# Gate matmuls of the first chunk moved from the mixing stage into the last attention iteration

**Trace summary.** One profiled execution on the slowest core, in us unless ns is written; L12 is line 12 of the kernel. 1 busy time (PEld: TensorE's weight loads), 2 busy tenths in 40 slices (PEclk: granted clock), 3 DMA queues, 4 the chain that ended last, 5 costly groups with the idle time before them and its releaser, 6 DMA issues.

```text
span 1262.8 us, 20699 instructions; the slowest of 8 cores (1254.3 to 1262.8 us)
## 1 busy us (share of the span) xinstructions
PE 1161.1 (92%) x7496; PEld 601.2 (48%) x7496; DVE 695.0 (55%) x980; ACT 389.1 (31%) x516; POOL 318.5 (25%) x337
## 2 busy tenths in 40 slices
PE   4799889898999954799999999999999999999997
PEld 3564364555575543444444444444444444444443
DVE  5797957687867579732254645472521352153125
ACT  4562343344432243532215153332021111101110
POOL 4203644355554332122215253330000000000000
PEclk9899999998999955899999999999999999999999
DMA  9936989996768962797225328675264136216102
GB/s 160 174 120 153 123 162 122 130 158 79 99 87 118 133 226 70 210 220 243 101 100 201 132 95 300 222 247 188 84 250 151 49 137 228 103 67 233 35 17 84
DMA packets 49442, 183.48 MB, mean 145 GB/s; under 512 B 5728, under 2 KB 20832, under 8 KB 39904
## 3 DMA queue, kind: packets, MB, share of 16 engines
q0 software_dynamic: 12544, 58.23, 28.7%
q1 hardware_dynamic: 36224, 120.78, 28.3%
q10 hardware_dynamic: 576, 3.15, 0.7%
HBM read 192.68 MB, written 57.66 MB: 198 GB/s over the span
## 4 chain that ended last, share of the span: by engine, by line
PE 80%; DVE 8%; issue 5%; DMA 3%; ACT 3%; POOL 0%; DVEq 0%; ACTq 0%; POOLq 0%; SPq 0%
PE ps L1121 24%; PE ps L1142 12%; PE ps L823 9%; PE ps L1046 9%; PE ps L874 7%; PE ps L1088 4%; PE ps L841 3%; PE ps L929 2%; PE ps L1056 2%; PE ps L1061 2%; DVE BM L415 2%; PE ps L860 2%; PE ps L1031 2%; DMA xin<-x 1%; DMA WB<-w_qkv 1%
## 5 line engine op out<-in xcount | busy, mean ns | idle before, releaser
L1121 PE MATMUL ps<-xT,WF 128*128 128x512 bf16 x1408 | 304.7, 379 | 0.0
L1121 PEld LDWEIGHTS ps<-xT,WF 128*128 128x128 bf16 x1408 | 137.7, 98 | 165.6
L823 PE MATMUL ps<-xT,WB 128*128 128x512 bf16 x768 | 180.7, 382 | 10.3 <-DVE RC L350 5.0
L744 DVE TENSOR_TENSOR AT<-ps,SG 128x512 bf16<-128x512 f32 x88 | 60.9, 692 | 209.1 <-PE ps L1121 204.2
L1142 PE MATMUL ps<-Wdn,AT 128*128 128x512 bf16 x704 | 152.6, 379 | 0.0
L1446 POOL TENSOR_SCALAR_AFFINE_SELECT PB<-PB 128x512 bf16<-128x512 bf16 x150 | 102.2, 701 | 122.1 <-ACT PB L1186 122.1
L1186 ACT ACTIVATE PB<-ps 128x1024 bf16<-128x1024 f32 (+1 forms) x96 | 80.2, 835 | 136.6 <-PE ps L841 135.3
L1346 ACT ACTIVATE SG<-ps 128x512 f32<-128x512 f32 x88 | 52.6, 598 | 225.5 <-PE ps L1121 221.9
L1046 PE MATMUL ps<-xT,WG 128*128 128x512 bf16 x512 | 115.7, 379 | 0.0
L823 PEld LDWEIGHTS ps<-xT,WB 128*128 128x128 bf16 x768 | 70.8, 98 | 91.5 <-issue 19.8
L1142 PEld LDWEIGHTS ps<-Wdn,AT 128*128 128x128 bf16 x704 | 68.8, 98 | 83.1 <-issue 0.2
(11 more groups left out here) (158 smaller groups left out, 1353.6 us busy)
## 6 DMA issues: line engine op xcount, KB each, us to landing
WF<-ffb SPq DMA_DIRECT2D x44, 1024.0 KB, 8.1
WG<-gtb SPq DMA_DIRECT2D x24, 512.0 KB, 3.5
ffb<-w_ff POOLq DMA_DIRECT2D x11, 1024.0 KB, 43.5
hscr<-HT POOLq DMA_DIRECT2D x16, 512.0 KB, 5.1
XJ<-hscr SPq DMA_DIRECT2D x16, 512.0 KB, 4.2
WB<-w_qkv POOLq DMA_DIRECT2D x5, 1536.0 KB, 14.8
out<-PRE SPq DMA_DIRECT2D x15, 512.0 KB, 2.7
XJ<-x POOLq DMA_DIRECT2D x14, 512.0 KB, 3.5
```

The source lines that it names most:

```text
L744: e.tensor_tensor(out=AT[:, f, :], in0=PS[1 + 2 * (f % 2)], in1=SG[:], op=ALU.mult).then_inc(v_at, 1)
L823: ins = e.matmul(PS[bank], lhsT=WB[it % 2][:, kt, off:off + 128], rhs=xT[:, kt, tc * 512:(tc + 1) * 512], start=(kt == 0), stop=(kt == NKT ...
L1121: ins = e.matmul(PS[2 * (f % 2) + which], lhsT=WF[kk % NWS][:, kt, which, (f % 2) * 128:(f % 2) * 128 + 128], rhs=xT[:, kt, qt * 512:(qt + ...
```

**Old kernel.**

| | us |
|---|---|
| median of 3 runs | 1266.87 (1265.21 to 1267.38) |
| profiled execution, its own time | 1264.71 |
| its span, slowest core (core 5) | 1262.8 |
| TensorE busy | 1161.1 (92%) |
| VectorE busy | 695.0 (55%) |
| ScalarE busy | 389.1 (31%) |
| GpSimd busy | 318.5 (25%) |

**Task.**

```python
proj = x @ w_in                       # q, k, v, state space input u, gate_logits (2 x 1024)
gate_logits = proj[..., 3 * QKV_WIDTH + SSM_WIDTH:].reshape(bsz, s, N_BRANCH, D_MODEL)
...                                   # y_attn: attention of three dilation groups, then w_attn_br
...                                   # y_ssm: state space, GELU, GLU, then w_ssm_br
gates = sigmoid(gate_logits + b_gate)
mixed = gates[..., 0, :] * y_attn + gates[..., 1, :] * y_ssm
h = layer_norm(DN_ALPHA * x + mixed @ w_out)
x = layer_norm(DN_ALPHA * h + (silu(h @ w_ff_gate) * (h @ w_ff_up)) @ w_ff_down)
```

**Patch.** The 16 gate sums of token chunk 0 are computed in iteration 5, one behind the values of each block (`gate_unit(e, bi)`), into bank 7. ScalarE copies each to SBUF, and it is stored to DRAM (`glog`) as float32; the mixing of chunk 0 loads them (`GL`) and has no gate matmuls. The two sums of the first channel block of chunk 1 (n = 8) are computed behind `chunk_outputs(0)` and `chunk_outputs(1)`, and stay in banks 4 and 5. The gate weights are now cast DRAM to DRAM in iteration 4, where the down projection's copies were; those are issued in the mixing stage. The loads of the state space's kernels go to GpSimd's queue, at blocks 4, 8 and 13. Some buffers share memory in a new way, hence the new waits.

```diff
@@ dve: norm_mul, y_out
+        if (hq, m) == (1, 6):
+            e.wait_ge(p_gate, 18)
...
     def y_out(e, q):
+        if q == 0:
+            e.wait_ge(p_gate, 17)
@@ pe_program
+                if it == 5:
+                    gate_unit(e, bi)
         values(e, 5, 15)
         for q in range(4):
             chunk_outputs(e, q)
             if q:
                 turn_outputs(e, q - 1)
+            if q < 2:
+                gate_unit(e, 16 + q)
@@ 
+    def gate_unit(e, u):
+        e.wait_ge(d_gh[u % 3], 16 * (u // 3 + 1))
+        if u >= 16:
+            e.wait_ge(v_acc, 79 + u)
+        elif u:
+            e.wait_ge(a_gst, u)
+        else:
+            e.wait_ge(a_vev, 48)
+        tc = u // 16
+        for kt in range(NKT):
+            ins = e.matmul(PS[u - 12 if tc else 7], lhsT=GH[u % 3][:, kt, :], rhs=xT[:, kt, tc * 512:(tc + 1) * 512],
+                           start=(kt == 0), stop=(kt == NKT - 1))
+        ins.then_inc(p_gate, 1)
@@ turn_outputs
+        if q == 0:
+            e.wait_ge(a_gst, 16)
@@ mixing
-                if n < 8:
-                    e.wait_ge(d_wgf[n % NWG], 16 * (n // NWG + 1))
-                else:
-                    e.wait_ge(d_wg[n % NWG], 16 * (n // NWG - (1 if n % NWG < 2 else 0)))
-                for br in range(2):
+                if n > 8:
+                    e.wait_ge(d_wg[n % NWG], 16 * ((n - 8) // NWG + (0 if n % NWG == 2 else 1)))
+                for br in range(2 if n > 8 else 0):
@@ act_program
+                if it == 5 and bi:
+                    gate_out(e, bi - 1)
...
+        gate_out(e, 15)
@@
+    def gate_out(e, u):
+        e.wait_ge(p_gate, u + 1)
+        if u == 0:
+            e.wait_ge(g_q, 48)
+        if u >= 2:
+            e.wait_ge(d_gst[u % 2], 16 * (u // 2))
+        e.activation(out=GS[u % 2][:], in_=PS[7], func=AF.Copy).then_inc(a_gst, 1)
@@ gelu
+            if q == 0 and bank == 0:
+                for i in range(2):
+                    e.wait_ge(d_gst[i], 128)
@@ act_mix
-                    e.activation(out=GT[br][n % 2][:], in_=PS[4 + br], func=AF.Sigmoid,
+                    e.activation(out=GT[br][n % 2][:], in_=PS[4 + br] if tc else GL[n % NWG][:, br, :], func=AF.Sigmoid,
@@ GpSimd: copies, the last iteration's loads, mixing
-                e.dma_start(out=fdb[:, 0:11, :], in_=w_fd_d[:, 0:11, :]).then_inc(d_cd, 16)
-                e.dma_start(out=fdb[:, 11:22, :], in_=w_fd_d[:, 11:22, :]).then_inc(d_cd, 16)
+                for n in range(0, 8, 2):
+                    e.dma_start(out=gtb[n:n + 2], in_=w_gate_d[n:n + 2]).then_inc(d_cg, 16)
...
+                if it == 5 and bi in (4, 8, 13):
+                    load_kernels(e, (4, 8, 13).index(bi))
...
-        for n in range(6):
-            load_wg(n)
...
+                if n == 5:
+                    e.dma_start(out=fdb[:, 0:11, :], in_=w_fd_d[:, 0:11, :]).then_inc(d_cd, 16)
+                if n == 18:
+                    e.dma_start(out=fdb[:, 11:22, :], in_=w_fd_d[:, 11:22, :]).then_inc(d_cd, 16)
@@ sp_program
+        def load_gh(u):
+            if u >= 3:
+                e.wait_ge(p_gate, u - 2)
+            e.dma_start(out=GH[u % 3][:], in_=gtb[u // 2 % 8, :, u % 2, :, :]).then_inc(d_gh[u % 3], 16)
...
+        def store_gate_sum(u):
+            e.wait_ge(a_gst, u + 1)
+            e.dma_start(out=glog[u // 2, :, u % 2, :], in_=GS[u % 2][:]).then_inc(d_gst[u % 2], 16)
...
+        def load_gate_sums(n):
+            if n >= NWG:
+                e.wait_ge(a_gate, 2 * (n - NWG) + 2)
+            e.dma_start(out=GL[n % NWG][:], in_=glog[n]).then_inc(d_gl[n % NWG], 16)
```

More of the change, by code:

```diff
@@ L58, in build_program @@
     w_u_d = din("w_u", [128, NKT, 512])
-    w_gate_d = din("w_gate", [8, 128, NKT, 2, 128])
+    w_gate_d = din("w_gate", [8, 128, 2, NKT, 128])
     ident_d = din("ident", [128, 128])
@@ L79, in build_program @@
     escr = nc.dram_tensor("escr", [4, 128, 3, 512], F32, kind="Internal").ap()
-    gtb = nc.dram_tensor("gtb", [8, 128, NKT, 2, 128], BF16, kind="Internal").ap()
+    gtb = nc.dram_tensor("gtb", [8, 128, 2, NKT, 128], BF16, kind="Internal").ap()
+    glog = nc.dram_tensor("glog", [8, 128, 2, 512], F32, kind="Internal").ap()
     ffb = nc.dram_tensor("ffb", [11, 128, NKT, 2, 256], BF16, kind="Internal").ap()
@@ L178, in build_program @@
     MX = [at("MX%d" % i, A0 + o, [128, 8, 512], BF16) for i, o in enumerate((18432, 22016))]
-    WG = [at("WG%d" % i, A0 + o, [128, NKT, 2, 128], BF16)
-          for i, o in enumerate((20480, 36352, 37376, 9216, 10240, 11264))]
+    WG, GL = ([at("%s%d" % (nm, i), A0 + o, shape, dt) for i, o in enumerate((20480, 36352, 37376, 9216, 10240, 11264))]
+              for nm, shape, dt in (("WG", [128, 2, NKT, 128], BF16), ("GL", [128, 2, 512], F32)))
+    GH = [at("GH%d" % i, A0 + o, [128, NKT, 128], BF16) for i, o in enumerate((7168, 7680, 3584))]
+    GS = [at("GS%d" % i, A0 + 18432 + 512 * i, [128, 512], F32) for i in range(2)]
     NWG = 6
@@ L221, in build_program @@
     d_kx = sem("d_kx")
-    d_w1, d_ul, d_mb, d_eq = sems("d_w1", 2), sems("d_ul", 4), sems("d_mb", 3), sems("d_eq", 2)
+    d_w1, d_ul, d_mb, d_eq = sems("d_w1", 2), sems("d_ul", 4), sems("d_mb", 4), sems("d_eq", 2)
     d_wgl, d_wbr, d_wg, d_wo = sem("d_wgl"), sem("d_wbr"), sems("d_wg", NWG), sem("d_wo")
-    d_wgf, d_gs = sems("d_wgf", NWG), sems("d_gs", NWG)
+    d_gh, d_cg, d_gst, d_gl = sems("d_gh", 3), sem("d_cg"), sems("d_gst", 2), sems("d_gl", NWG)
+    a_gst = sem("a_gst")
     d_cf, d_cd, d_cb = sem("d_cf"), sem("d_cd"), sem("d_cb")
@@ L979, in chunk_outputs @@
         scb = SCB[q % 3]
-        e.wait_ge(d_mb[q % 3], 16 * (q // 3 + 1))
+        e.wait_ge(d_mb[q], 16)
         e.wait_ge(v_gen, V["hp", 2 * q + 1])
@@ L1035, in mixing @@
                 n = tc * 8 + dt
-                if n < 8:
-                    e.wait_ge(d_wgf[n % NWG], 16 * (n // NWG + 1))
-                else:
-                    e.wait_ge(d_wg[n % NWG], 16 * (n // NWG - (1 if n % NWG < 2 else 0)))
-                for br in range(2):
+                if n > 8:
+                    e.wait_ge(d_wg[n % NWG], 16 * ((n - 8) // NWG + (0 if n % NWG == 2 else 1)))
+                for br in range(2 if n > 8 else 0):
                     if tc >= 3 and dt == 0:
                         e.wait_ge(v_ht, 4 * (tc - 2))
-                    if 2 * n + br >= 2:
-                        e.wait_ge(a_gate, 2 * n + br - 1)
+                    e.wait_ge(a_gate, 2 * n + br - 1)
                     for kt in range(NKT):
-                        ins = e.matmul(PS[4 + br], lhsT=WG[n % NWG][:, kt, br, :], rhs=xT[:, kt, csl],
+                        ins = e.matmul(PS[4 + br], lhsT=WG[n % NWG][:, br, kt, :], rhs=xT[:, kt, csl],
                                        start=(kt == 0), stop=(kt == NKT - 1))
@@ L1324, in act_mix @@
                 for br in range(2):
-                    e.wait_ge(p_gate, 2 * n + br + 1)
+                    if tc:
+                        e.wait_ge(p_gate, 2 * n + br + 1)
+                    else:
+                        e.wait_ge(d_gl[n % NWG], 16 * (n // NWG + 1))
                     if n >= 2:
                         e.wait_ge(v_ms, n - 1)
-                    e.activation(out=GT[br][n % 2][:], in_=PS[4 + br], func=AF.Sigmoid,
+                    e.activation(out=GT[br][n % 2][:], in_=PS[4 + br] if tc else GL[n % NWG][:, br, :], func=AF.Sigmoid,
                                  bias=bgate[:, br * 8 + dt:br * 8 + dt + 1]).then_inc(a_gate, 1)
@@ L1432, in pool_program, with load_kernels @@
         pool_mix(e)
+    def load_kernels(e, q):
+        if q == 0:
+            e.wait_ge(p_qk, 80)
+        elif q == 1:
+            e.wait_ge(p_pv, 80)
+        elif q == 2:
+            e.wait_ge(v_gen, V["hp", 5])
+        e.dma_start(out=SCB[q % 3][:], in_=mscr[q, :, 2:5, :]).then_inc(d_mb[q], 16)
     def rope_add(e, it, c):
@@ L1492, in pool_mix @@
                     ln_shift(e, tc - 2, dt - 3)
-                if n < 2:
-                    load_wg(6 + n)
                 if n == 2:
@@ L1575, in load_input_map @@
             e.dma_start(out=W1[q % 2][:], in_=mscr[q, :, 1, :]).then_inc(d_w1[q % 2], 16)
-        def load_kernels(q):
-            e.dma_start(out=SCB[q % 3][:], in_=mscr[q, :, 2:5, :]).then_inc(d_mb[q % 3], 16)
         e.wait_ge(p_v, 40)
@@ L1585, in sp_program @@
         load_phases(1)
+        def load_gh(u):
+            if u >= 3:
+                e.wait_ge(p_gate, u - 2)
+            e.dma_start(out=GH[u % 3][:], in_=gtb[u // 2 % 8, :, u % 2, :, :]).then_inc(d_gh[u % 3], 16)
         e.wait_ge(p_v, 48)
         load_inputs(0)
+        e.wait_ge(d_cg, 64)
+        for u in range(3):
+            load_gh(u)
         load_input_map(1)
         load_inputs(1)
[L1591 to L1602, removed]
+        def store_gate_sum(u):
+            e.wait_ge(a_gst, u + 1)
+            e.dma_start(out=glog[u // 2, :, u % 2, :], in_=GS[u % 2][:]).then_inc(d_gst[u % 2], 16)
+        for u in range(16):
+            store_gate_sum(u)
```

(47 more changed lines are left out.)

**Outcome.** Run time went up by 0.97%.

| | before | after |
|---|---|---|
| ratio of the times, 95% interval | | 1.0097 (1.0052 to 1.0143) |
| single runs, us | 1265.21 to 1267.38 | 1276.48, 1277.19, 1282.68 |
| profiled execution, its own time, us | 1264.71 | 1282.68 |
| its span, slowest core, us | 1262.8 (core 5) | 1281.1 (core 1) |
| mean granted clock of that core | 0.961 | 0.968 |

The predicted time was 1246.5 us. The profiled execution is the longest of the three.

The account below looks back on a forecast made before the run. VectorE was taken to set the pace between 450 and 510 us, TensorE in mixing. The terms, -31 + 1.5 + 6 + 5 - 2 = -20.5 us, gave 1246.5 us, between 1238 and 1257, chance of faster 0.92.

Parts of the forecast that it names:

- All 31.05 us of gate sums come off the path, less 1.5 us of handoffs: Mixing: 16 + 2 gate sums leave at 3.45 us a pair, -31.05 us; handoffs over eight blocks lose 1.5 us.
- Sixteen sums fit beside VectorE once the clock comes back: Iteration 5: sixteen sums, 27.6 us at full clock, fit beside VectorE (43 of 60 us); most of the clock returns.
- The forecast path to a slower kernel, a clock that stays at half: Iteration 5: 85 us of TensorE work in 60, about 6.5 us slower at 1273 us; chance of slower 0.06.
- Iteration 5 costs 6 us and the outputs 5 us more, a warmer clock gives 2 back: Iteration 5: delayed VectorE scan inputs, +6 us; outputs: two sums and a later first GELU, +5, clock recovery avoided, -2.
- The added traffic, 8 MB, falls where the queues carry 67 to 118 GB/s and costs nothing: Added traffic of 4 MB of weights and 4 MB of sums, where queues carry 67 to 118 GB/s: charged nothing.

**Why the prediction was wrong.**

**The main cause.** The change also moves two copies of the down projection's weights (DRAM to DRAM, float32 to bfloat16, 5.8 MB read and 2.9 MB written each) from iteration 4 into mixing, and the prediction never priced them. Moved alone, in the kernel before, they make it 34.2 us slower (ratio 1.0270, 1.0252 to 1.0288). With everything else of the change and without the copies the kernel is 21.0 us faster (1246.1 us, ratio 0.9834). The two add up to 13.2 us, and the whole change measured 12.3 us slower.

**How the copies cost.** The first one held the load of gate weights for 45.6 us, where the median had been 3.5 us, just where mixing had become the stage that eats them: TensorE idled 14.4 us and ran two pairs of sums at a lowered clock (0.78 on average from 600 to 630 us), 4.3 us more. Put back alone, this copy cost 17.6 us. The second held a store of normalised rows for 32.1 us; VectorE waited 16.6 us for the buffer, and the stretch from the first output projection to the feed-forward grew from 143.6 to 160.9 us. By difference it cost some 16 us.

**"All 31.05 us of gate sums come off the path, less 1.5 us of handoffs": right.** Without the copies, the mixing of chunks 0 and 1 went from 100.4 to 70.9 us, 29.5 us less where 29.55 was forecast. A gate-free block takes 1.73 us of TensorE, back to back, and TensorE waited 1.7 us there for VectorE's products where it had waited 0.4.

**"Sixteen sums fit beside VectorE once the clock comes back": right.** The granted clock between 450 and 510 us rose from 0.50 to between 0.83 and 0.94. The forecast path to a slower kernel, a clock that stays at half, did not happen.

**"Iteration 5 costs 6 us and the outputs 5 us more, a warmer clock gives 2 back": right within 2 us.** 9 us were forecast and 10.8 us measured without the copies: 7.5 us up to the first matmul of the outputs (it started 76.0 us after the last projection, where it had been 68.5), and 3.3 us in the outputs, for the forecast 5 - 2. The warmer clock shows in the first 32 matmuls of the outputs, 3.5 us where they had taken 4.9; the first GLU matmuls still ran slow. That the forecast of 20.5 us less comes so near the 21.0 us without the copies is partly luck: between the two profiled executions the difference is 17.6 us (spans of 1262.8 and 1245.2 us).

**"The added traffic, 8 MB, falls where the queues carry 67 to 118 GB/s and costs nothing": nearly right for iteration 5, and the step that failed for the rest.** The reading left out the first 20 us of that stretch, which carried 279 GB/s. In iteration 5 traffic rose from between 67 and 279 GB/s to between 199 and 251 GB/s. On the slowest core TensorE waited 9.0 us in four places for ScalarE, which waited for stores of sums (two took 11.7 and 10.2 us, issued right behind 1.3 MB of state space operands), but the stretch is only 1.3 us longer than in the kernel without copies on another core, where those waits were 0.9 us. The claim looked at the sums' own 8 MB in the stage they moved to. It left out the 17.3 MB (11.5 read, 5.8 written) that the same diff pushed into the stage where TensorE is the limit and weights are read just in time. Put at nothing without a reason, they cost 33 to 34 us, and turned 21 us faster into 12 us slower.

**Not a way out: iteration 4.** With the copies issued there again, behind the 12.6 MB of gate weight copies that the change needs, the kernel was 21.4 us slower than before (1287.59 us, ratio 1.0169): they ran 98 us, into iteration 5, and TensorE waited 45.5 us for the first gate weights; loads for the state space's scan took 48 us beside them. In 22 pieces through mixing they left the kernel 7.9 us faster than before (ratio 0.9938).

**What to carry to other kernels.**

When work is moved into an idle stage, list every transfer that is displaced to make room for it, and price each in the stage where it lands: here the displaced copies cost 34 us and the moved matmuls gained 21. A large copy that nobody waits for is still not free: ask which just-in-time loads and buffer-releasing stores share the engines with it, and compare its duration (39.5 us) with the lead of those loads. If it has to sit there, cut it into pieces: that gave back 20 of the 33 us. Ask too which loads and stores are issued to the same queue as the copy.

**What the runs showed of the hardware.**

A converting copy from DRAM to DRAM filled the DMA engines at a low rate, and held up loads of another queue. In the kernel before, the two copies were issued at 385 us and the slower one took 56.2 us. The profile counts them by the bytes they write (385 to 441 us; packets, MB, share of 16 engines' time):

```profile
q0 software_dynamic: 285, 5.77, 85.8%
```

By the 11.5 MB read that is 205 GB/s, at 86% of the engines. `q0` carries what GpSimd issues: from 550 to 860 us of the kernel before 18.08 MB, where the sizes of GpSimd's transfers add up to 17.8 MB. `q1` carries the loads of SyncE. The DMA queues of the changed kernel, 574 to 611 us, while the copy runs (packets, MB, share of 16 engines' time):

```profile
q0 software_dynamic: 380, 3.72, 74.2%
q1 hardware_dynamic: 501, 2.68, 23.9%
...
WG<-gtb SPq DMA_DIRECT2D x3, 512.0 KB, 29.2
```

and the same stretch of the kernel without copies:

```profile
q1 hardware_dynamic: 1632, 7.24, 58.6%
q0 software_dynamic: 278, 1.01, 8.0%
...
WG<-gtb SPq DMA_DIRECT2D x5, 512.0 KB, 3.5
```

The median load of gate weights took 29.2 us with the copy under way and 3.5 without it. A packet of the queue with the copy (q0) held an engine for 0.742 x 16 x 37 / 380 = 1.16 us, one of the loads' queue (q1) for 0.239 x 16 x 37 / 501 = 0.28 us. The packets of both were nearly as many (380 and 501), and the loads got 2.68 MB through where they had 7.24 MB. With the copies in iteration 4 it was starker. The queues from 441 to 485 us of that kernel:

```profile
q0 software_dynamic: 222, 4.33, 84.1%
q1 hardware_dynamic: 291, 1.12, 13.4%
```

Here a packet of the copies took 0.841 x 16 x 44 / 222 = 2.67 us, and the loads moved 1.12 MB in 44 us. The Trainium skill, in DMA: Bandwidth & Descriptors, section Queues, rings and completion order, states that each DMA engine "round-robins between the queue rows it has work for, at *packet* granularity". The packet counts here, 380 to 501 and 222 to 291, agree with turns of about one for one: a load would then wait for one long packet of the copy for nearly each short one of its own. The kernel with the copies in 22 pieces agrees as well, from 574 to 611 us:

```profile
q0 software_dynamic: 1265, 2.67, 51.7%
q1 hardware_dynamic: 1280, 5.30, 48.0%
```

The engines were as full (51.7 + 48.0%, where it was 74.2 + 23.9%), the counts are one for one, but a packet of q0 took only 0.517 x 16 x 37 / 1265 = 0.24 us, and the loads got 5.30 MB through, not 2.68. That this turn-taking is the whole mechanism was not tested by itself.

It does not have to be the mechanism of the second hole. The slow store of normalised rows was issued by GpSimd, to the copy's own queue, and landed at 717.7 us, 2.4 us after the copy (677.5 + 37.8 us). It may have waited behind the copy in that queue; the same store issued from SyncE's queue would show it, and was not run.
